# Forget gates and causal mask added to the attention scores by TensorE instead of VectorE

**Profile.** The page is one execution under the profiler, slowest core; times in us unless marked ns, Lnnn a source line. Parts: engine busy times, 40 slices in busy tenths (PEclk is TensorE's granted clock), DMA queues, the critical chain, the costliest instruction groups (busy, mean ns, idle before and its releaser), DMA issues.

```text
span 3904.0 us, 36881 instructions
## 1 busy us (share of the span) xinstructions
PE 2519.7 (65%) x11992; PEld 1552.0 (40%) x11992; DVE 2367.5 (61%) x5585; ACT 519.0 (13%) x1187; POOL 2272.4 (58%) x2086
## 2 busy tenths in 40 slices
PE   6889775356887876657786876656697750033354
PEld 5666664242554643433554543423373320000011
DVE  4153799865447887655448977655535878844410
ACT  2121220121102311111102311111100000000000
POOL 1000255456665676767665676766766678777775
PEclk8889887676898987877898997876698875555678
DMA  4313587579998999999999999999999999999998
GB/s 141 112 57 135 212 307 281 203 250 358 377 413 341 380 404 374 331 358 358 366 413 346 387 407 377 347 346 349 333 410 385 391 395 335 365 405 407 408 409 355
DMA packets 372174, 1300.61 MB, mean 333 GB/s; under 512 B 39952, under 2 KB 69648, under 8 KB 366864
## 3 DMA queue, kind: packets, MB, share of 16 engines
q0 software_dynamic: 294912, 1073.87, 72.0%
q1 hardware_dynamic: 71312, 211.80, 14.6%
q10 hardware_dynamic: 5760, 12.59, 0.8%
HBM read 1285.12 MB, written 12.98 MB: 333 GB/s over the span
## 4 chain that ended last, share of the span: by engine, by line
PE 28%; DVE 21%; POOL 20%; DMA 12%; issue 10%; DVEq 4%; ACT 3%; SPq 0%; POOLq 0%; ACTq 0%
POOL ring L636 11%; PE bank L1313 11%; POOL ring L648 10%; DVE ring L972 9%; DMA ring<-in_ev,idxT 8%; PE bank L1302 5%; PE bank L1323 3%; PE bank L1523 3%; PE bank L1577 2%; DMA arena<-d_rows 1%; PE bank L1500 1%; DVE nm L1154 1%; DMA ring<-in_eu,eidx 1%; DVE arena L925 1%; DVE arena L1148 1%
## 5 line engine op out<-in xcount | busy, mean ns | idle before, releaser
L636 POOL DMA_INDIRECT ring<-in_eu,eidx x1024 | 1174.3, 1147 | 1145.0 <-DVE eidx L1269 426.3
L648 POOL DMA_INDIRECT ring<-in_ev,idxT x1024 | 1086.4, 1061 | 461.0 <-issue 292.0
L972 DVE CUSTOM_DVE_ANT_0 ring<-ring,h_cur 128x1024 f32<-128x1024 f32 x1024 | 1212.9, 1221 | 227.9 <-DMA ring<-in_eu,eidx 224.2
L1302 PE MATMUL bank<-ring,wide 128*32 128x512 f32 x4096 | 714.2, 832 | 548.8 <-DMA ring<-in_ev,idxT 535.7
L1313 PE MATMUL bank<-arena,wslot 128*128 128x256 f32 (+1 forms) x3248 | 752.7, 390 | 47.8 <-ACT arena L749 37.3
L1313 PEld LDWEIGHTS bank<-arena,wslot 128*128 128x128 f32 (+1 forms) x3248 | 626.7, 195 | 213.4 <-issue 113.4
L1302 PEld LDWEIGHTS bank<-ring,wide 128*32 128x32 f32 x4096 | 144.9, 135 | 952.9 <-issue 931.1
L1323 PE MATMUL bank<-arena 128*128 128x128 f32 x1408 | 226.6, 323 | 47.2 <-ACT arena L795 34.2
L1323 PEld LDWEIGHTS bank<-arena 128*128 128x128 f32 x1408 | 207.2, 231 | 81.1 <-ACT arena L795 44.3
L1523 PE MATMUL bank<-arena 128*128 128x64 f32 x528 | 114.4, 398 | 170.8 <-ACT arena L830 170.8
L1523 PEld LDWEIGHTS bank<-arena 128*128 128x128 f32 x528 | 105.7, 303 | 184.0 <-ACT arena L830 184.0
(11 more groups left out here) (229 smaller groups left out, 2475.1 us busy)
## 6 DMA issues: line engine op xcount, KB each, us to landing
wslot<-in_w_pq SPq DMA_DIRECT2D x64, 576.0 KB, 7.7
wslot<-in_w_mix SPq DMA_DIRECT2D x24, 1536.0 KB, 10.3
wslot<-in_w_qkv SPq DMA_DIRECT2D x48, 512.0 KB, 6.6
wslot<-in_w_fqk SPq DMA_DIRECT2D x32, 512.0 KB, 7.6
wslot<-in_w_out SPq DMA_DIRECT2D x8, 2048.0 KB, 10.5
ring<-in_eu,eidx POOLq DMA_INDIRECT x1024, 6.7
ring<-in_ev,idxT POOLq DMA_INDIRECT x1024, 8.5
wslot<-in_w_z SPq DMA_DIRECT2D x16, 512.0 KB, 6.8
```

Source lines behind the costliest of these rows:

```text
L636: pool.indirect_dma_start(out=ring[:, UPOS[k] % NR, :], out_offset=None, in_=eu, in_offset=bass.IndirectOffsetOnAxis(ap=eidx[:, n % (2 * T ...
L648: pool.indirect_dma_start(out=ring[:, VPOS[k] % NR, :], out_offset=None, in_=ev, in_offset=bass.IndirectOffsetOnAxis(ap=idxT[:, n % (2 * T ...
L972: dve.tensor_tensor_reduce(out=row, in0=row, in1=h_cur[:, n % 3, :], scale=1.0, scalar=0.0, op0=ALU.mult, op1=ALU.add, accum_out=dots[:, n ...
L1302: last = pe.matmul(BY[k][32 * j:32 * j + 32, :], wide32[:, at:at + 32], ring[:, VPOS[4 * q + j] % NR, k * 512:(k + 1) * 512], start=(m == ...
```

**Old kernel.**

| what | before |
|---|---|
| median of 3 runs | 3906.62 us (3899.17 to 3917.91) |
| profiled execution, its span | 3905.78 us, 3904.0 us |
| PE / PEld busy | 2519.7 us (65%) / 1552.0 us (40%) |
| DVE / ACT / POOL busy | 2367.5 us (61%) / 519.0 us (13%) / 2272.4 us (58%) |
| attention of block 0, 160 to 325 us | PE 135.61, DVE 72.00 us busy, granted clock 0.87 |
| attention of block 1, 860 to 1020 us | PE 102.48, DVE 89.78 us busy, granted clock 0.66 |
| attention of block 2, 1690 to 1895 us | PE 131.85, DVE 116.72 us busy, granted clock 0.68 |
| attention of block 3, 2560 to 2820 us | PE 169.94, DVE 146.18 us busy, granted clock 0.68 |

**Reference program.**

```python
c = jnp.cumsum(log_f, axis=1).transpose(0, 2, 1)
for i in range(s_len // Q_BLOCK):          # Q_BLOCK = 128
    lo, hi = i * Q_BLOCK, (i + 1) * Q_BLOCK
    sc = jnp.einsum('bqhd,bkhd->bhqk', q[:, lo:hi], k[:, :hi]) * scale
    sc = sc + c[:, :, lo:hi, None] - c[:, :, None, :hi]
    causal = (lo + jnp.arange(Q_BLOCK))[:, None] >= jnp.arange(hi)[None, :]
    sc = jnp.where(causal, sc, -1e30)
    p = jax.nn.softmax(sc, axis=-1)
    outs.append(jnp.einsum('bhqk,bkhd->bqhd', p, v[:, :hi]))
```

**Modification.** The cumulated gate is stored with its sign turned (L1008: L - U for U - L), and one row of it is loaded to one partition where it was broadcast to 128. On the scores' PSUM accumulation two more products are put: a row of ones (128 wide) with the gate's row, over all keys, and the identity with the mask (0 or -1e30), over the last 128 keys. VectorE's subtractions and the mask's preparation go; the maximum and the exponential read the scores in PSUM, so the scores' bank is given back by the exponential and no longer by the maximum. The eight banks become one tensor, so that one operation can span two.

```diff
-        SB = [[BY[0:1], BY[0:1]]] + [[B[0:2], B[2:4]]] * (NB - 1)
+        SB = [[BY[0], BY[0]]] + [[banks[:, 0:1024], banks[:, 1024:2048]]] * (NB - 1)
...
-                sp.dma_start(cB[b][:, j, 0:W], d_rows[row:row + 1, 0:W].to_broadcast([P, W])).then_inc(s_cb[j], 16)
+                sp.dma_start(cB[b][0:1, j, 0:W], d_rows[row:row + 1, 0:W]).then_inc(s_cb[j], 16)
...
-                    sp.wait_ge(s_sc[1], (MA // 2) * b + m // 2 + 1)
+                    sp.wait_ge(s_S[1], (MA // 2) * b + m // 2 + 1)
...
-            pool.memset(negup[:, :], 1e30)
+            pool.memset(negup[:, :], -1e30)
...
-                    act.activation(sx[b][:, r, 0:w], sx[b][:, r, 0:w], ACT.Exp, bias=nm[:, r:r + 1],
+
+                    act.wait_ge(s_T, max(0, MA * b + m - 1))
+                    act.activation(sx[b][:, r, 0:w], SB[b][r][:, 0:w], ACT.Exp, bias=nm[:, r:r + 1],
...
-                dve.tensor_tensor(U, U, L, ALU.subtract)
+                dve.tensor_tensor(U, L, U, ALU.subtract)
...
-                if m == 0 and b:
-                    dve.wait_ge(g["oT"], TT * (b + 1))
                 if m < MA:
-                    i, mm, r = m // 4, m % 4, m % 2
-                    j, qt = divmod(mm, TT)
-                    nk = TT * b + qt + 1
-                    if qt == 0:
-                        dve.wait_ge(s_cb[j], 16 * (4 * b + i + 1))
-                        dve.tensor_tensor(cBd[b], cB[b][:, j, b * T:(b + 1) * T].rearrange("p (a b) -> p a b", a=TT),
-                                          negup[:, None, :].to_broadcast([P, TT, P]), ALU.add)
-                        dve.drain()
+                    r, w = m % 2, (TT * b + m % TT + 1) * P
                     dve.wait_ge(s_S[r], (MA // 2) * b + m // 2 + 1)
-
-                    dve.wait_ge(s_T, max(0, MA * b + m - 1))
-                    n_full = (nk - 1) * P
-                    for k0 in range(0, n_full, 512):
-                        k1 = min(n_full, k0 + 512)
-                        dve.tensor_tensor(sx[b][:, r, k0:k1], SB[b][r][k0 // 512][:, 0:k1 - k0], cB[b][:, j, k0:k1],
-                                          ALU.subtract)
-                    off = n_full % 512
-                    dve.tensor_tensor(sx[b][:, r, n_full:n_full + P], SB[b][r][n_full // 512][:, off:off + P],
-                                      cBd[b][:, qt, :], ALU.subtract)
-                    dve.drain()
-                    dve.tensor_reduce(nm[:, r:r + 1], sx[b][:, r, 0:nk * P], AX.X, ALU.max, negate=True).then_inc(s_sc[r], 1)
+                    dve.wait_ge(s_ex[r], (MA // 2) * b + m // 2)
+                    dve.tensor_reduce(nm[:, r:r + 1], SB[b][r][:, 0:w], AX.X, ALU.max, negate=True).then_inc(s_sc[r], 1)
...
-                    pe.wait_ge(s_sc[r], (MA // 2) * b + m // 2)
+                    pe.wait_ge(s_ex[r], (MA // 2) * b + m // 2)
                     if b == 0:
-                        pe.wait_ge(s_sc[1 - r], (m + 1) // 2)
+                        pe.wait_ge(s_ex[1 - r], (m + 1) // 2)
+                    if qt == 0:
+                        pe.wait_ge(s_cb[j], 16 * (4 * b + i + 1))
                     rows_ = slice(FD * j, FD * (j + 1))
                     for k0 in range(0, w, 512):
                         k1 = min(w, k0 + 512)
-                        last = pe.matmul(SB[b][r][k0 // 512][:, 0:k1 - k0], fqS[rows_, i, qt * P:(qt + 1) * P],
-                                         kh[b][rows_, i % 2, k0:k1], start=True, stop=True)
+                        pe.matmul(SB[b][r][:, k0:k1], fqS[rows_, i, qt * P:(qt + 1) * P],
+                                  kh[b][rows_, i % 2, k0:k1], start=True, stop=False)
+                        last = pe.matmul(SB[b][r][:, k0:k1], ones[0:1, :], cB[b][0:1, j, k0:k1], start=False, stop=k1 < w)
+                    last = pe.matmul(SB[b][r][:, w - P:w], ident[:, :], negup[:, :], start=False, stop=True)
                     last.then_inc(s_S[r], 1)
```

More of the change, by code:

```diff
@@ L207, in dram @@
             return nc.dram_tensor(name, list(shape), F32, kind="Internal").ap()
-        B = [ctx.enter_context(nc.psum_tensor(f"bank{i}", [P, 512], F32)) for i in range(8)]
+        banks = ctx.enter_context(nc.psum_tensor("banks", [P, 8 * 512], F32))
+        B = [banks[:, 512 * i:512 * (i + 1)] for i in range(8)]
         BY = B[6:8]
@@ L322, in build @@
         pT_ = r.take(SEQ // P, P)
-        cBd_ = r.take(TT, P)
         oTf_ = r.take(4, T)
@@ L333, in build @@
         vh0, sx0 = ring[:, 7, 512:1024], ring[:, 8, 0:512]
-        pT0, cBd0 = ring[:, 8, 512:768], ring[:, 8, 768:1024]
+        pT0 = ring[:, 8, 512:768].rearrange("p (a b) -> p a b", a=2)
         fkst0, kh0, cB0, sx0 = (v.rearrange("p (a b) -> p a b", a=2) for v in (fkst0, kh0, cB0, sx0))
-        pT0, cBd0 = (v.rearrange("p (a b) -> p a b", a=2) for v in (pT0, cBd0))
         vh0 = vh0.rearrange("p (a b c) -> p a b c", a=2, b=TT)
@@ L344, in build @@
         Osb, kh, vh, cB = ([a] + [v] * (NB - 1) for a, v in ((Osb0, Osb_), (kh0, kh_), (vh0, vh_), (cB0, cB_)))
-        sx, pT, cBd, oTf = ([a] + [v] * (NB - 1) for a, v in ((sx0, sx_), (pT0, pT_), (cBd0, cBd_), (oTf0, oTf_)))
+        sx, pT, oTf = ([a] + [v] * (NB - 1) for a, v in ((sx0, sx_), (pT0, pT_), (oTf0, oTf_)))
         PN, PF = [BY] + [B[4:6]] * (NB - 1), [BY] + [B[2:4]] * (NB - 1)
-        SB = [[BY[0:1], BY[0:1]]] + [[B[0:2], B[2:4]]] * (NB - 1)
+        SB = [[BY[0], BY[0]]] + [[banks[:, 0:1024], banks[:, 1024:2048]]] * (NB - 1)
         TB = [BY[1:2]] + [B[4:6]] * (NB - 1)
```

**After the run.** The edit cost 1.7% of the run time.

The changed kernel took 3966.92 us (median of 10 runs, 3953.71 to 3992.03) against 3900.85 us in the runs of the kernel before beside it: ratio 1.0173, 95% interval 1.0139 to 1.0206, slower by 1.7%. The profiled execution took 3976.15 us, its span 3974.4 us.

A forecast was written before the change was run, and what follows sets the result against it. In blocks 1 to 3 the maximum's start was to count, not transfers. Block 3 was taken at 0.7 us for its 16 steps, plus 11 us, blocks 1 and 2 about zero, block 0 some microseconds either way: 3915 us, 3880 to 3945.

The forecast's parts named there:

- same: Whole kernel: the case that the time stays the same, chance 0.52, beside faster 0.18 and slower 0.30.
- The ring of a step: Attention, blocks 1 to 3: DVE, ACT and PE work in turn; 48 steps lose 0.8 to 1.9 us, at most about 65 us.
- The size of TensorE's addition: Scores in block 3: gates' and mask's columns add about 2.0 us a step at the high clock, 3.6 us by block means.
- the block's means: PE passes in block 3: 744 ns for 512 columns, 309 ns for 128, making the addition 3.6 us.
- net loss of 0.7 us a step: Block 3's 16 steps: 0.7 us taken as loss, plus 11 us; blocks 1 and 2 about zero.
- The way to the faster side: Attention: PE idles less, gets the high clock, products and sums shorten about 1 us a step, 3865 us; faster 0.18.
- Held bank and reads from PSUM: Attention: ACT reads PSUM instead of SBUF at no great difference; no size given, the held bank not mentioned.

**Why the prediction was wrong.**

The prediction was 3915 us, 3880 to 3945, with "same" as the likeliest case (0.52). The time was 3966.92 us, slower by 1.7%. The main cause: the gates' product works with a single row, and with such products among its work PE is granted less of its clock although it is busier, 0.60 in the attention of block 3 after 0.68. With the same columns on 128 rows the clock there was 0.77, and the kernel took 3891.86 us, 0.3% less than before; with the one row put back, and load and buffers left as they were, 3973.36 us. So the one-row form accounts for about 80 us (75 against the changed kernel, 87 by the ratios of the two runs), more than the whole loss. It shows where the change acts: from first to last maximum the attention of the four blocks took 541 us together before, 594 us in the changed kernel, 534 us with 128 rows and 599 us with the one row put back.

**The ring of a step: right.** The prediction said that maximum, exponential, value products, expert sums and scores turn in a ring, that VectorE would lose 0.8 to 1.9 us of work a step, and that TensorE would give it back before the next maximum. With neither product on TensorE the kernel took 3837.01 us against 3899.23 us: what VectorE is spared is worth about 62 us, where the prediction had put at most about 65 (its 48 steps at 0.8 to 1.9 us make 38 to 91 us, and 65 is the middle of that). With the products added to the kernel before and VectorE's work kept, it took 4034.65 us. That costs 135 us for 159 us more of busy PE, so most of TensorE's added work shows in the time.

**The size of TensorE's addition: this step failed.** The prediction gave 2.0 us for a step of block 3 at the high clock and 3.6 us by the block's means, and settled on a net loss of 0.7 us a step there and zero in blocks 1 and 2. Measured from the first maximum to the last, over 15 steps, block 3 lost 1.4 us a step (216.4 to 237.7 us), block 2 the same (173.4 to 194.6), block 1 0.1 (123.0 to 124.8) and block 0 0.6 (127.8 to 137.3). The high figure was near the truth: gates and mask took 52.7 us of PE in 15 steps of block 3, 3.5 us a step. The figure for the high clock was somewhat low, since the score passes it was taken from had 896 columns: with 128 rows a step with 1,024 columns took 4.51 us at the high clock for scores, gates and mask (2744.53 to 2749.04), after 1.98 us for the scores alone, so 2.5 us more. Yet the net loss that the prediction saw at that clock, nothing to 0.6 us a step, fits the kernel with 128 rows: at a granted clock of 0.77 its block 3 took 217.5 us, against 216.4 before. What was wrong was to settle near the lower figure, as if the added products left the clock as it was or better; with the one row it fell to 0.60, and waiting for scores in block 3 grew from 4.4 us, in 5 of the block's 16 steps (the prediction wrote 5 of 14), to 47.9 us in 14 steps, the entry into the block left out.

**The way to the faster side: turned round by the one row.** The prediction's strongest way to the faster side was that PE idles less and so is granted the high clock. PE did get busier, 88% of block 3's stretch (209.27 of 239 us) after 68% (149.24 of 218 us), and its clock went down, 0.68 to 0.60. With 128 rows it went as that way had it: busy 80% (174.17 of 219 us), and the clock went up to 0.77, though the time fell only to 3891.86 us and not to 3865. The trace of the changed kernel shows the one-row form in a step of block 3 (start, duration; L1510 are the value products, L1285 the expert sums, L1485 the scores, L1487 the gates, L1488 the mask, L1497 the transposes):

```profile
2778.41 3.67 PE L1510 MATMUL banks<-arena 128*128 128x64 f32 x16 [2.42 <-ACT arena L832]
2782.01 3.64 PE L1285 MATMUL banks<-ring,wide 128*32 128x512 f32 x16
2785.58 2.07 PE L1485 MATMUL banks<-arena 64*128 64x512 f32 x2
2787.59 2.07 PE L1487 MATMUL banks<-arena,ones 1*128 1x512 f32 x2
2789.59 2.07 PE L1485 MATMUL banks<-arena 64*128 64x512 f32 x2
2791.59 2.07 PE L1487 MATMUL banks<-arena,ones 1*128 1x512 f32 x2
2793.59 0.80 PE L1488 MATMUL banks<-negup,ident 128*128 128x128 f32 x2
2794.17 1.70 PE L1497 MATMUL banks<-ident,arena 128*128 128x128 f32 x7
```

PE had stood idle for 2.42 us before. From 2778.41 to 2795.87 it has work without a break, and each pair of passes over 512 columns takes 2.07 us, where it takes 1.12 us at the high clock. The granted clock has two levels, 0.50 (1.2 GHz) and 1.00 (2.4 GHz), and in that stretch (its length, the busy time of PE, PEld, DVE, ACT and POOL, then the clock) it is the low one throughout:

```profile
2778.00:2796.00 18.00, 17.47 (x49) 7.96 (x49) 7.40 (x13) 0.68 (x2) 12.32 (x12) 0.50 0.88 309
```

In a step of the kernel with 128 rows the same products (L1487 scores, L1489 gates, L1490 mask) run at the high level, 1.12 and 1.13 us a pair, and stay there through the mask:

```profile
2744.53 1.12 PE L1487 MATMUL banks<-arena 64*128 64x512 f32 x2
...
2745.59 1.13 PE L1489 MATMUL banks<-arena,frac 128*128 128x512 f32 x2
...
2748.66 0.38 PE L1490 MATMUL banks<-negup,ident 128*128 128x128 f32 x2
```

So the one-row product isn't slow in itself; 512 columns take 1.12 us in either form at the high clock. In the changed kernel too a one-row pair took 1.12 us at 2757.09 us. The one-row product makes slow what stands beside it in the ring: in block 3 transposes took 26.1 us with the one row and 15.3 us with 128, value products 48.5 and 39.1 us. In the kernel before they had taken 17.9 and 47.8 us, so against it the one row slowed the transposes and left the value products as slow as they were; 128 rows shortened both.

The Trainium skill, "TensorE: Matmul & The Clock Gate", section "Why this matters for your kernels", says that a single product with 32 rows takes the time of one with 128; for one row the trace agrees, 1.12 against 1.13 us. The same page, Part 1 (the clock gate), says that the array's clock follows how busy PE has lately been and that idle gaps lower it. That would have given the prediction's faster side, and with 128 rows the trace goes that way (0.68 to 0.77). With the one row PE stayed at the low level through 17 us without a gap, and there the measurement decides.

**Held bank and reads from PSUM: no cost that shows.** The prediction saw no great difference in ScalarE's reads and didn't weigh the bank. A maximum over 1,024 columns took 1,224 ns from PSUM and 1,219 ns from SBUF, the exponential 1,114 and 1,147 ns, and with the bank held until the exponential but no added product the kernel took 3837.01 us, 62 us less than before.

Put together, in differences of medians: VectorE spared, -62 us; the mask's product, +6 us, within the spread; the gates' columns on 128 rows with their broadcast load, 3843.07 to 3891.86 us, +49 us; the one row in place of 128, with its lighter load, +75 us. The sum is +68 us, as it must be, since each step starts where the one before ends. A sum that could have failed is that of the two parts measured apart, -62 us for VectorE and +135 us for the products added to the kernel before: +73 us, where the change measured +66 us.

It stays open which property of the one-row product counts, the rows of the array at work, the reading from one partition or the value of the weights (1 against 1/128), and how many rows would be enough; none of these was tried.

**What to carry to other kernels.**

A product that only broadcasts a row has the columns of any other, and in a ring that waits on TensorE its cost is theirs. Give such a product all 128 rows (the row broadcast, the weights 1/128), which was worth about 80 us here, and read the granted clock of its stretch and the durations of its neighbours before judging it. Moving work to TensorE pays where the columns it adds cost less than the work taken away: here, against 3899.23 us before, the kernel with the mask moved and the gates left out, which shows only what the mask costs, took 3843.07 us, and the whole one with the gates moved in the better form 3891.86 us. So even in that form the gates' columns used up nearly all that VectorE was spared.

**What the runs showed of the hardware that was not expected.**

A busy PE is not granted the high clock as such. With products of one row among its work it was busy 88% of block 3's attention at a clock of 0.60; with the same columns on 128 rows 80% (174.17 of 219 us) at 0.77. In the changed kernel the clock also fell in the midst of running products: a one-row pair of 512 columns took 1.12 us at 2740.93 us, the next, shorter one of 384 columns 1.64 us at 2742.82 us, and PE had worked without a gap since 2733.55 us; the same shape took 0.91 us at 2773.79 us, at the high clock. In these stretches PE (the first busy time) was busy throughout, while the clock went from 1.00 to 0.50:

```profile
2740.00:2742.00 2.00, 2.00 (x5) 0.48 (x5) 2.00 (x5) 0.00 (x0) 1.70 (x2) 1.00 0.37 80
2742.00:2744.00 2.00, 2.00 (x5) 0.77 (x4) 1.09 (x2) 0.00 (x0) 1.68 (x2) 0.70 0.71 229
2744.00:2746.00 2.00, 2.00 (x8) 1.61 (x8) 0.77 (x1) 0.00 (x0) 1.41 (x2) 0.50 0.90 307
```
